# Squares summed ahead of a projection's last tile, a held weight queue, and one chunk fewer behind the last down tile

**Profile.** How to read it: one execution, slowest core, us unless ns; L and a number is a source line. 1 busy time by engine, 2 the same in 40 slices (tenths; PEclk the granted TensorE clock), 3 DMA queues, 4 the chain that set the end, 5 groups by cost and what they waited for, 6 DMA issues and landing times.

```text
span 1544.3 us, 31324 instructions
## 1 busy us (share of the span) xinstructions
PE 1496.4 (97%) x12608; PEld 1435.3 (93%) x12608; DVE 1145.4 (74%) x2186; ACT 832.3 (54%) x1509; POOL 52.2 (3%) x60
## 2 busy tenths in 40 slices
PE   5999999999999999999999999999999999999997
PEld 3898898999998999989999989999999999999997
DVE  4757666888646577759997678878966888888774
ACT  3655544655435646447555555645455754645453
POOL 1000002000000000010001000000000200000000
PEclk8999999999999999999999999999999999999998
DMA  9655565576776452454555543443446444444430
GB/s 395 247 199 189 197 234 195 206 278 253 272 270 261 173 201 87 155 200 164 178 180 193 218 164 112 171 183 137 155 153 243 144 158 161 167 164 140 167 131 28
DMA packets 47839, 290.50 MB, mean 188 GB/s; under 512 B 9992, under 2 KB 12296, under 8 KB 13136
## 3 DMA queue, kind: packets, MB, share of 16 engines
q1 hardware_dynamic: 38880, 280.83, 48.9%
q10 hardware_dynamic: 8816, 7.67, 1.5%
HBM read 286.09 MB, written 2.39 MB: 187 GB/s over the span
## 4 chain that ended last, share of the span: by engine, by line
PE 55%; DVE 2%; ACT 1%; issue 1%; POOL 0%; DVEq 0%; POOLq 0%; ACTq 0%
PE bank L1351 16%; PE bank L1357 16%; PE bank L1352 16%; PE bank L1601 2%; PE sums L1526 1%; PE sums L1416 1%; PE bank L1390 1%; PE bank L1395 1%; PE bank L1389 1%; PE bank L1508 1%; PE bank L1499 1%; DVE macc L2047 0%; DVE w_lo L2042 0%; ACT w_hi L1649 0%; DVE x L2047 0%
## 5 line engine op out<-in xcount | busy, mean ns | idle before, releaser
L1351 PE MATMUL bank<-h_hi,w_hi 128*128 128x256 f32 x2256 | 634.0, 288 | 8.9 <-ACT h_hi L1746 3.7
L1352 PE MATMUL bank<-h_hi,w_lo 128*128 128x256 f32 x2256 | 623.5, 284 | 0.0
L2042 DVE TENSOR_TENSOR w_lo<-ring,w_hi 128x1024 fp32r<-128x1024 f32 x436 | 524.0, 1223 | 104.9 <-ACT w_hi L1649 102.2
L1357 PE MATMUL bank<-h_lo,w_hi 128*128 128x256 f32 x2256 | 577.0, 284 | 0.2 <-DVE h_lo L2047 0.2
L1649 ACT ACTIVATE w_hi<-ring 128x1024 fp32r<-128x1024 f32 x436 | 449.1, 1054 | 131.8 <-PE bank L1357 131.2
L1351 PEld LDWEIGHTS bank<-h_hi,w_hi 128*128 128x128 f32 x2256 | 433.8, 192 | 22.7 <-issue 17.7
L1352 PEld LDWEIGHTS bank<-h_hi,w_lo 128*128 128x128 f32 x2256 | 434.2, 192 | 0.6 <-issue 0.5
L1357 PEld LDWEIGHTS bank<-h_lo,w_hi 128*128 128x128 f32 x2256 | 406.2, 192 | 0.4 <-DVE h_lo L2047 0.4
L1351 PE MATMUL bank<-a_hi,w_hi 128*128 128x256 f32 x352 | 99.7, 283 | 0.3 <-DVE a_lo L2047 0.3
L1352 PE MATMUL bank<-a_hi,w_lo 128*128 128x256 f32 x352 | 98.3, 279 | 0.0
L1357 PE MATMUL bank<-a_lo,w_hi 128*128 128x256 f32 x352 | 98.2, 279 | 0.0
(11 more groups left out here) (344 smaller groups left out, 2371.0 us busy)
## 6 DMA issues: line engine op xcount, KB each, us to landing
ring<-weights SPq DMA_DIRECT2D x266, 1024.0 KB, 4.9
pos_bias<-scratch ACTq DMA_DIRECT2D x4, 512.0 KB, 5.6
x<-x_t ACTq DMA_DIRECT2D x1, 1024.0 KB, 6.6
scratch<-line ACTq DMA_DIRECT2D x1, 1024.0 KB, 4.9
mem_x<-mem_t ACTq DMA_DIRECT2D x1, 1024.0 KB, 5.5
mem_second<-mem_t ACTq DMA_DIRECT2D x1, 1024.0 KB, 6.2
out_t<-x SPq DMA_DIRECT2D x2, 512.0 KB, 2.6
co<-const SPq DMA_DIRECT2D x1, 462.0 KB, 6.9
```

The source lines that it names most:

```text
L1351: pe.matmul(to, WH[:, b % SPLIT, o, :], hi[:, k, :], start=(i == 0), stop=False)
L1352: pe.matmul(to, WL[:, b % SPLIT, o, :], hi[:, k, :], start=False, stop=False)
L1357: last = pe.matmul(to, WH[:, b % SPLIT, o, :], lo[:, k, :], start=False, stop=(i == n - 1))
L2042: ve.tensor_tensor(WL[:, b % SPLIT], ring_half(b), WH[:, b % SPLIT].bitcast(F32), ALU.subtract).then_inc(w_lo_v, 1)
```

**Old kernel.**

| | before |
|---|---|
| time, median of 3 runs | 1545.51 us |
| the profiled execution's own time | 1546.15 us |
| its span | 1544.3 us |
| TensorE (PE) busy | 1496.4 us, 97% |
| VectorE (DVE) busy | 1145.4 us, 74% |
| ScalarE (ACT) busy | 832.3 us, 54% |
| GpSimd (POOL) busy | 52.2 us, 3% |
| granted TensorE clock, mean | 0.991 |
| weight chunks (`ring<-weights`) | 266 of 1 MB |

**Reference program.**

```
def rmsnorm(x, g):
    return x * rsqrt(mean(x * x) + EPS) * g
...
for l in range(2):                    # first block
    sh1, sc1, g1, sh2, sc2, g2 = split(c @ mod_w[l] + mod_b[l], 6)
    h = rmsnorm(x, norm1_g[l]) * (1 + sc1) + sh1
    x = x + g1 * mixer(h)             # ends in the output projection (wo1)
    h = rmsnorm(x, norm2_g[l]) * (1 + sc2) + sh2
    x = x + g2 * conv_ffn(h)          # ends in the down projection (dn)
x = rmsnorm(x, final_g)
for l in range(2):                    # second block
    h = rmsnorm(x, norm_pre[l])
    merged = sum(sigmoid(h @ w_gate[l, n]) * (branch_n(h) @ w_branch[l, n]) for n in range(5))
    x = x + rmsnorm(merged @ w_out[l], norm_post[l])      # projection wo2
```

**Patch.** Three edits. In a projection whose tiles are made inside the collection of squares, a new step `presum` stands between tile 6 and tile 7: TensorE sums GpSimd's partial sum and the square of tile 5 there, and the root keeps tiles 6 and 7. The step for a modulation chunk behind the last down tile is left out, and that chunk comes at a later place. The weight queue (SyncE), once it has issued the last shift chunk, waits until that has landed before it issues more.

```diff
+            if tiles and k == KD - 1:
+                state["begun"].add(i)
+                p.add("presum", i=i, n=n, atts=p.counts.get("att", 0))
             if tiles and k < KD:
                 after.append(tiles(k))
...
-        p.add("root", i=i, n=None if state["all_by_pe"][i] else state["added"][i], atts=p.counts.get("att", 0), mode=mode)
+        p.add("root", i=i, n=None if state["all_by_pe"][i] else state["added"][i], atts=p.counts.get("att", 0), mode=mode,
+              part=EARLY_SQUARES if i in state["begun"] else 0)
...
             ps = fm("dn", dn[j], j=j, l=l).ps
-            some_mod()
+            if j < KD - 1:
+                some_mod()
             return ps
...
+EARLY_SQUARES = KD - 2
...
                 sp.dma_start(ring[c % RING][:], weights[c]).then_inc(loaded[c % RING], 16)
+                if kind == "mod" and what == (0, 0, 3):
+                    wait_loaded(sp, c)
...
+            def presum(st):
                 if st.i > 0:
                     pe.wait_ge(mean_ready, st.i)
                 if st.atts > 0:
                     pe.wait_ge(o_norm, st.atts)
-                if st.n is not None:
-                    pe.wait_ge(sq_sum, ADDED * (st.n + 1))
-                    pe.matmul(sums[:, 0:S], ones, mean2[:], start=True, stop=False)
-                for k in range(0 if st.n is None else ADDED + 1, KD):
+                pe.wait_ge(sq_sum, ADDED * (st.n + 1))
+                pe.matmul(sums[:, 0:S], ones, mean2[:], start=True, stop=False)
+                for k in range(ADDED + 1, EARLY_SQUARES):
+                    pe.wait_ge(sq_done, KD * st.i + k + 1)
+                    pe.matmul(sums[:, 0:S], ones, hb[:, k, :], start=False, stop=False)
+
+            def root(st):
+
+                if not st.part:
+                    if st.i > 0:
+                        pe.wait_ge(mean_ready, st.i)
+                    if st.atts > 0:
+                        pe.wait_ge(o_norm, st.atts)
+                    if st.n is not None:
+                        pe.wait_ge(sq_sum, ADDED * (st.n + 1))
+                        pe.matmul(sums[:, 0:S], ones, mean2[:], start=True, stop=False)
+                for k in range(st.part or (0 if st.n is None else ADDED + 1), KD):
                     pe.wait_ge(sq_done, KD * st.i + k + 1)
                     m = pe.matmul(sums[:, 0:S], ones, hb[:, k, :], start=(st.n is None and k == 0), stop=(k == KD - 1))
                 m.then_inc(sums_ready, 1)
```

More of the change, by code:

```diff
@@ L188, in plain @@
         return p.matrix([tile_cols(name, lead, [(c0 + P * j, P)], rows) for j in range(n)])
-    state = dict(parts=[], summed=None, loaded=None, added={}, all_by_pe={})
+    state = dict(begun=set(), parts=[], summed=None, loaded=None, added={}, all_by_pe={})
     def mod(l, g, part):
@@ L1402, in bias @@
                 pe.matmul(claim(st.ps)[:], relr[:, st.hp, :], bkt[:], start=True, stop=True).then_inc(ready, 1)
-            def root(st):
+            def presum(st):
                 if st.i > 0:
@@ L1625, in from_h @@
                 linear([(claim(st.ps)[:, 0:S], st.subs)], XH, XL)
-            do = dict(bias=bias, root=root, norm=norm, mem_again=mem_again, mod=mod, modred=modred, tm=tm, tr=tr,
+            do = dict(bias=bias, presum=presum, root=root, norm=norm, mem_again=mem_again, mod=mod, modred=modred, tm=tm, tr=tr,
                       cum=cum, idx=idx, qkf=from_h, gate1=from_h, lg=lg, tp=tp, pv=pv, ot=ot, y1=y1, wo1=wo1, up=up,
```

**Outcome.** Slower: a run takes 1.2% more time than it did.

The changed kernel takes 1563.42 us (median of 4 runs, 1561.78 to 1565.18) against 1545.48 us before (median of 4 runs; the first three gave 1545.51): a ratio of 1.0118, 95% interval 1.0106 to 1.0130. It is 17.9 us slower, where 12.5 us were forecast, and it lies 1.9 us above the forecast range. The profiled execution took 1562.8 us, with a span of 1561.0 us.

What follows compares the result with a forecast made beforehand. TensorE runs tiles without a gap and waits at each root for the last tile's squares, so their timing counts. 4.7 + 3.4 + 2.7 + 3.0 + 0.2 + 0.5 - 2.0 = 12.5 us slower: 1558.0 us, range 1552.5 to 1561.5.

Steps and rivals of the forecast that it cites:

- the first wo2: First layer of the second block: tile 7 waits for GpSimd's adds, ending at 1206.49; root about 3.0 us later.
- The square of tile 5: Output and down projections: ScalarE makes it after weight splits released by tile 6's end, so tile 7 starts later.
- the two output projections: Tile 7 starts 2.3 us later in each, sums taken off the root give little back: 4.7 us slower together.
- the second down projection: Tile 7 starts 4.0 us later behind three splits, the square and a sum; 3.4 us slower counted.
- The first down projection: Tile 7 starts 4.0 us later; 2.7 us slower counted, as the dropped chunk returns something.
- the gain of the dropped chunk: First down projection: leaving out the chunk's step returns something, already within the 2.7 us; moving it costs perhaps 0.5 us elsewhere.
- The last wo2: Last root: the new step gains nothing there and costs 0.2 us.
- Holding the queue at the start: TensorE waits 3.76 us for the shift chunk at the start; holding later weight chunks may give 2 us.
- later weight chunks share the transfer: Start: premise that later chunks share the transfer during the shift chunk's wait, so holding them may give 2 us.
- tile 7 (24 products at 0.118 us, 2.8 us): First wo2: tile 7's length once GpSimd's adds end, used for the root ending about 3.0 us later.

**Why it became slower, and why the forecast was too small.**

The main cause, shown: the new step makes TensorE wait ahead of tile 7 for operands that come late. With that step taken out, and the other two edits kept, the kernel took 1545.26 us against 1545.21 us before; with it, 1563.42 us. In the trace TensorE waits 11.6 us at the new step, and where it waits longest the clock falls to half. The table gives the time between the starts of two roots' logarithms on ScalarE (each worked out by subtracting two rows of one trace) and shows where the loss goes. Each stretch ends with the root named. In the fifth column TensorE made extra products during the waits; in the last the new step was left out in the first wo2 alone. Every column is one execution.

| stretch up to the root of | before | without the step | after | after, waits filled | after, not in the first wo2 |
|---|---|---|---|---|---|
| output projection, layer 0 | 230.00 | 229.00 | 230.16 | 229.96 | 229.87 |
| down projection, layer 0 | 218.88 | 218.19 | 222.72 | 222.12 | 222.13 |
| output projection, layer 1 | 206.55 | 206.52 | 208.46 | 207.26 | 207.20 |
| down projection, layer 1 (from the memory's root) | 42.28 | 41.91 | 47.45 | 45.92 | 45.93 |
| first wo2 | 316.72 | 316.83 | 322.46 | 319.39 | 315.98 |
| last wo2 | 314.05 | 314.03 | 314.33 | 314.32 | 314.32 |

Point by point, the step's cost as "after" less "without the step":

- The square of tile 5 stands on ScalarE behind weight splits that the end of tile 6 releases, so tile 7 waits for it. This was right. For the two output projections 4.7 us were forecast, and the traces give 1.2 and 1.9, where the first varies by about 1 us with the start. The forecast's own rows give 2.1 us for each and not 2.3: from 0.3 us ahead of the split at 673.80 to the end of the square at 675.16 and one sum of 0.43 us. For the second down projection 3.4 us were forecast and 5.5 came, 1.7 of it by the half clock; in the execution of the last column, where the clock stayed up, 4.0. With GpSimd's part alone summed ahead, which takes this wait out everywhere, the kernel took 1552.08 us.
- The first down projection: 2.7 us were forecast, with the gain of the dropped chunk taken off. The step costs 4.5 us there, and the dropped chunk gives 0.7 back. The term was too small: the root behind tile 7 idles 2.98 us for the last square, where it was 1.61 in the kernel before and 2.11 without the step, so what was summed ahead is waited for behind.
- In the first wo2 GpSimd's adds come late, and tile 7 waits for them. This was right, but 3.0 us were forecast and 5.6 came, 2.4 of it by the half clock behind the wait. With the step left out there the kernel took 1558.88 us.
- The last wo2: 0.2 us were forecast, and the traces give 0.3.
- Holding the queue at the start: a gain of 2.0 us was forecast. This was wrong: alone it took 1545.37 us against 1545.21 (ratio 0.9990 to 1.0009), and the shift chunk's product began 0.18 us earlier in that trace. The step that failed is "later weight chunks share the transfer": what the product waited for was the last of the chunk's 16 parts, which landed 1.0 us behind the fifteenth before and 1.3 us behind it with the queue held. In the changed kernel's trace that part was not late and the product began 1.15 us earlier, but such a difference shows in no time of the held queue.

The step of the sum that failed most is "tile 7 (24 products at 0.118 us, 2.8 us)": it took the full clock for granted behind a wait that the same forecast put there. In the profiled execution the granted clock was 0.51 for 3.4 us behind the idle 2.98 us of the second down projection, and 0.50 for 4.8 us behind the idle 3.88 us of the first wo2, which costs 1.7 and 2.4 us. In the first wo2 TensorE was then kept at work during the wait, and the clock stayed at 1.00: the stretch fell by 3.1 us, about 1 us of which belongs to another stretch at half clock, soon after the root of the second down projection, that was shorter in that execution. The time of that kernel was 1559.55 us (1557.73 to 1564.44). In the second down projection the same filling took off 1.5 us, but the execution without the new step in the first wo2 gives the same time there with the wait left idle (45.93 against 45.92 us), so the half clock behind that wait is a matter of the execution, and filling is not shown to cure it. By these traces the missing 5.4 us are about 4 us of half clock and the 2 us at the start that did not come; the other terms' errors nearly cancel, which is luck: the two output projections were forecast 1.6 us too high and the first down projection about 1 us too low.

What stays open: with only GpSimd's part summed ahead and no new step in the first wo2, so that neither wait is left, five sums ahead of tile 7 still cost 3 us (1548.1 us, ratio 1.0013 to 1.0032), of which 2.2 us are the sums' own length; the rest was not isolated, though that trace shows 1.7 us lost at half clock where the kernel before has the full clock. Open too is what decides whether the clock falls behind a wait of some 3 us.

**What to carry to other kernels.**

Work that is moved ahead of a long piece of work must have its operands there by then: look in the other engines' order for what stands in front of the operand, here splits that the end of the previous tile releases. Shortening a chain helps only if its last wait is not for something behind it: in the output projections and the first down projection the root waited for the square of tile 7 in any case, so sums taken off it came back as idle time. And a wait that a change puts on TensorE is to be counted with what follows it, since the products behind a long wait may run at half the clock (2.4 us lost behind the 3.88 us here).

**What was not expected of the hardware.**

In the changed kernel's trace the clock fell behind waits of 2.98 and 3.88 us in the midst of work at full clock, though not behind the 1.08 us of the second output projection, nor ahead of tile 7 in the first down projection, where the wait was 2.81 us and the products followed at 0.12 us. In another execution, of the kernel without the new step in the first wo2, the same wait in the second down projection (2.97 us) was followed by the full clock. So stretches of half clock come and go between executions of the same work. The time of the unchanged kernel lay between 1542.8 and 1548.2 us in the later comparisons, where its first four runs differed by 0.4 us, so that effects of 1 us are not seen there in few runs.

One 1 MB chunk lands in 16 parts, and its consumer waits for the last: before the change 15 parts of the last shift chunk had landed by 30.45 us and the sixteenth at 31.46. In four of the eight traces this part came 1.0 to 1.5 us behind the others, and in four at most 0.4 us behind them.
